# A hybrid attention, SSD and MoE layer: keys stored in group order, and another order of the first loads and products

**Profile.** How to read it: one execution, slowest core, us unless ns; L and a number is a source line. 1 busy time by engine, 2 the same in 40 slices (tenths; PEclk the granted TensorE clock), 3 DMA queues, 4 the chain that set the end, 5 groups by cost and what they waited for, 6 DMA issues and landing times.

```text
span 2249.9 us, 27249 instructions
## 1 busy us (share of the span) xinstructions
PE 2122.2 (94%) x9554; PEld 1652.9 (73%) x9554; DVE 1610.5 (72%) x1605; ACT 1277.0 (57%) x1311; POOL 202.0 (9%) x145
## 2 busy tenths in 40 slices
PE   6999999999999999779999999999999999999991
PEld 4788887677777778667777777777777777777770
DVE  5232234556666644459999989999999999998985
ACT  4243333265555542337777767777777777776761
POOL 0000000011320200000101010000101000101003
PEclk9999999899999999879999999999999999999995
DMA  7221232122220473339999999999999999999975
GB/s 235 75 72 55 71 99 89 62 90 77 82 76 20 154 258 113 145 130 356 364 364 357 366 362 356 364 364 357 353 367 358 359 360 361 366 344 346 374 292 197
DMA packets 236826, 539.22 MB, mean 240 GB/s; under 512 B 12423, under 2 KB 23999, under 8 KB 236704
## 3 DMA queue, kind: packets, MB, share of 16 engines
q1 hardware_dynamic: 222864, 489.60, 60.9%
q0 software_dynamic: 8192, 29.36, 3.5%
q10 hardware_dynamic: 5712, 19.47, 2.2%
HBM read 508.41 MB, written 29.99 MB: 239 GB/s over the span
## 4 chain that ended last, share of the span: by engine, by line
PE 52%; issue 16%; DMA 13%; DVE 12%; ACT 5%; POOL 1%; SPq 0%; DVEq 0%; ACTq 0%; POOLq 0%
PE bank L564 14%; PE bank L565 14%; PE bank L566 14%; DMA raw<-in_w_dram 11%; DVE wlo L553 6%; ACT whi L548 4%; DVE arena L1021 1%; PE bank L1288 1%; PE bank L1319 1%; PE bank L1431 1%; PE bank L1458 1%; PE bank L1941 1%; PE bank L1934 1%; DVE t_lo L1817 1%; POOL raw L1588 1%
## 5 line engine op out<-in xcount | busy, mean ns | idle before, releaser
L553 DVE TENSOR_TENSOR wlo<-raw,whi 128x2048 fp32r<-128x2048 f32 x444 | 1014.0, 2295 | 228.2 <-ACT whi L548 227.1
L548 ACT ACTIVATE whi<-raw 128x2048 fp32r<-128x2048 f32 x444 | 848.7, 1915 | 238.8 <-DMA raw<-in_w_dram 128.7
L564 PE MATMUL bank<-whi,t_hi 128*128 128x512 f32 x1312 | 527.6, 402 | 19.4 <-DVE t_lo L1817 14.6
L566 PE MATMUL bank<-whi,t_lo 128*128 128x512 f32 x1312 | 513.3, 391 | 0.0
L565 PE MATMUL bank<-wlo,t_hi 128*128 128x512 f32 x1312 | 513.2, 391 | 0.0
L564 PEld LDWEIGHTS bank<-whi,t_hi 128*128 128x128 f32 x1312 | 255.2, 195 | 93.4 <-issue 43.9
L566 PEld LDWEIGHTS bank<-whi,t_lo 128*128 128x128 f32 x1312 | 255.2, 195 | 50.5
L565 PEld LDWEIGHTS bank<-wlo,t_hi 128*128 128x128 f32 x1312 | 255.5, 195 | 46.5 <-issue 1.0
L564 PE MATMUL bank<-t_hi,whi 128*128 128x512 f32 x608 | 247.4, 407 | 0.0
L566 PE MATMUL bank<-t_hi,wlo 128*128 128x512 f32 x608 | 240.6, 396 | 0.0
L565 PE MATMUL bank<-t_lo,whi 128*128 128x512 f32 x608 | 240.5, 396 | 0.0
(11 more groups left out here) (248 smaller groups left out, 2067.6 us busy)
## 6 DMA issues: line engine op xcount, KB each, us to landing
raw<-in_w_dram SPq DMA_DIRECT2D x384, 1024.0 KB, 7.2
raw<-in_w_in_dram SPq DMA_DIRECT2D x42, 1024.0 KB, 5.1
y_d<-arena ACTq DMA_DIRECT2D x32, 512.0 KB, 7.4
raw<-in_w_branch_ssm_dram SPq DMA_DIRECT2D x8, 1024.0 KB, 12.1
raw<-in_w_in_dram SPq DMA_DIRECT2D x8, 512.0 KB, 5.3
yt_d<-arena SPq DMA_DIRECT2D x16, 256.0 KB, 2.3
arena<-yt_d SPq DMA_DIRECT2D x4, 1024.0 KB, 9.9
arena<-gate_d SPq DMA_DIRECT2D x2, 2048.0 KB, 11.0
```

What stands on the lines that cost most here:

```text
L548: nc.scalar.activation(whi[:, g.slot], raw[:, g.slot], ACT.Copy).then_inc(hi_done, 1)
L553: nc.vector.tensor_tensor(wlo[:, g.slot], raw[:, g.slot], whi[:, g.slot].bitcast(F32), ALU.subtract).then_inc(lo_done, 1)
L564: nc.tensor.matmul(ps, a_hi, b_hi, start=start, stop=False)
L566: return nc.tensor.matmul(ps, a_lo, b_hi, start=False, stop=stop)
```

**Starting point.**

| | before |
|---|---|
| median of 3 runs, us | 2250.59 (2246.08 to 2256.47) |
| the profiled execution's own time, us | 2251.83 |
| its span, us | 2249.9 |
| PE busy | 2122.2 us (94%) |
| DVE busy | 1610.5 us (72%) |
| ACT busy | 1277.0 us (57%) |
| mean granted TensorE clock | 0.972 |
| DMA, whole span | 539.22 MB, mean 240 GB/s |

**Computes.**

```python
ATTN_GROUPS = ((128, 1), (512, 4), (2048, 16))      # (window, dilation), 8 heads of 64 each; SEQ = 512, D_MODEL = 1024

h = rmsnorm(x, norm_mix[l])
x = x + hybrid_mixer(h, w_in[l], rel_bias, ...)
h = rmsnorm(x, norm_ffn[l])
x = x + moe_ffn(h, router_w[l], router_b[l], w1[l], b1[l], w2[l], b2[l])
return rmsnorm(x, norm_final)

# in hybrid_mixer
proj = h @ w_in
q, k, v, z, xbc, dt_raw, gate_logits = jnp.split(proj, SPLIT_POINTS, axis=-1)
...
# in dilated_window_attention: the sequence is split into `dilation` residue classes
t = t.reshape(b, sub_len, dilation, h, hd).transpose(0, 2, 1, 3, 4)
...
logits = jnp.einsum('znqhd,znkhd->znhqk', qb, kc) * (hd ** -0.5)
...
logits = jnp.where(valid[None, :, None], logits + bias[None, None], -jnp.inf)
```

**Patch.** Keys: the copy out of PSUM writes the keys of the dilated groups sorted by residue class, and the score matmul reads 128 neighbours. Loads: x is the first DMA, ahead of the constants and the small rows; a Sqrt on a constant is ScalarE's first instruction, and the copies of the column rows stand behind the third square. First products: the q panel's first tile waits for t_lo block by block, and the bucket-table matmuls stand behind its second tile. Some semaphores are merged. The diff:

```diff
@@ -377,6 +378,10 @@
             v = row.rearrange("p (t i) -> p t i" if g == 0 else "p (i t) -> p t i", t=TT)
             return v if t is None else v[:, t]
 
+        def in_tiles(ap):
+
+            return ap.rearrange("p (t i) -> p t i", t=TT)
+
         def turned_tiles(ap):
 
             v = ap.rearrange("p (t i) -> p t i", t=TT)
@@ -393,14 +398,14 @@
             wba_v = w_branch_attn.rearrange("a (k p) n -> p (a k) n", p=P)
             wbs_v = w_branch_ssm.rearrange("a (k p) n -> p (a k) n", p=P)
             wo_v = w_out.rearrange("a (k p) n -> p (a k) n", p=P)
+            for half in range(2):
+                sp.dma_start(x_t[:, 2 * half:2 * half + 2], x_rows[:, 2 * half:2 * half + 2]).then_inc(xm_in[half], 16)
             sp.dma_start(cst[:], consts[:, 0:C_END]).then_inc(const_in, 16)
             sp.dma_start(ldrows[0:96], conv_w.rearrange("a j (f p) -> (a j f) p", p=P)).then_inc(cols_in, 16)
             sp.dma_start(ldrows[96:120], conv_b.rearrange("a (f p) -> (a f) p", p=P)).then_inc(cols_in, 16)
             sp.dma_start(ldrows2[0:8], norm_mix.rearrange("a (f p) -> (a f) p", p=P)).then_inc(cols_in, 16)
             sp.dma_start(ldrows2[8:24], gate_bias.rearrange("a (f p) -> (a f) p", p=P)).then_inc(cols_in, 16)
             sp.dma_start(ldrows2[24:40], ssm_norm_w.rearrange("a (f p) -> (a f) p", p=P)).then_inc(cols_in, 16)
-            for half in range(2):
-                sp.dma_start(x_t[:, 2 * half:2 * half + 2], x_rows[:, 2 * half:2 * half + 2]).then_inc(xm_in[half], 16)
             sp.dma_start(hotb, buckets).then_inc(buckets_in, 16)
             def load_panel(i):
@@ -628,12 +633,14 @@
 
 
         def mixer_act(act):
-            act.wait_ge(cols_psum, 1)
-            nc.scalar.activation(cols[:, 0:120], bank[:, 6, 0:120], ACT.Copy)
-            nc.scalar.activation(cols[:, 120:160], bank[:, 7, 0:40], ACT.Copy).then_inc(cols_ready, 1)
+            act.wait_ge(ones_set, 1)
+            nc.scalar.activation(small[:, 172:176], small[:, 168:172], ACT.Sqrt)
             for t in range(TT):
                 act.wait_ge(xm_in[t // 2], 16)
                 if t == TT - 1:
+                    act.wait_ge(cols_psum, 1)
+                    nc.scalar.activation(cols[:, 0:120], bank[:, 6, 0:120], ACT.Copy)
+                    nc.scalar.activation(cols[:, 120:160], bank[:, 7, 0:40], ACT.Copy).then_inc(cols_ready, 1)
                     act.wait_ge(cols_ready, 1)
                 nc.scalar.activation(bank[:, 2 * t:2 * t + 2].rearrange("p a b -> p (a b)"), x_t[:, t], ACT.Square,
                                      accum_out=ms[:, t:t + 1]).then_inc(msq_done, 1)
@@ -673,9 +680,11 @@
                     if f == 12:
                         act.wait_ge(gate_late_saved, 16 * 4)
                     nc.scalar.activation(gate_row(f), bank[:, from_bank], ACT.Identity, bias=col_gb(f)).then_inc(act_out, 1)
+                elif name == "k":
+                    nc.scalar.activation(in_tiles(k_of[i][:, j]), group_tokens(bank[:, from_bank], i), ACT.Copy)\
+                        .then_inc(act_out, 1)
                 else:
-                    dst = {"k": k_of, "v": v_of}[name][i]
-                    nc.scalar.activation(dst[:, j], bank[:, from_bank], ACT.Copy).then_inc(act_out, 1)
+                    nc.scalar.activation(v_of[i][:, j], bank[:, from_bank], ACT.Copy).then_inc(act_out, 1)
 
             for name in ("q", "k", "v"):
                 ahead(order[name, 0] + 1)
@@ -859,6 +868,7 @@
 
 
         def mixer_pool(pool):
+            nc.gpsimd.memset(small[:, 168:172], 1.0).then_inc(ones_set, 1)
             pool.wait_ge(const_in, 16)
             for f in range(16):
                 if f == 9:
@@ -1177,12 +1187,13 @@
                     m = nc.tensor.transpose(bank[:, k, t * P:(t + 1) * P], x_t[:, t, k * P:(k + 1) * P], ident)
                     if t == TT - 1:
                         m.then_inc(ht_psum, 1)
-            pe.wait_ge(ht_lo, KD)
-
-            pe.wait_ge(table_rows_in, 16)
-            for g in range(NG):
-                nc.tensor.matmul(bank[0:HPG, 5 + g, 0:BR], hotb[:, 3 * BR + HPG * g:3 * BR + HPG * g + HPG],
-                                 hotb[:, BR * g:BR * g + BR], start=True, stop=True).then_inc(rel_psum, 1)
+
+            def table_rows():
+                pe.wait_ge(table_rows_in, 16)
+                for g in range(NG):
+                    nc.tensor.matmul(bank[0:HPG, 5 + g, 0:BR], hotb[:, 3 * BR + HPG * g:3 * BR + HPG * g + HPG],
+                                     hotb[:, BR * g:BR * g + BR], start=True, stop=True).then_inc(rel_psum, 1)
+
             def step_sizes():
 
                 pe.wait_ge(dtw_lo, 1)
@@ -1209,6 +1220,8 @@
                     w = gr[k // per]
                     if j == 0 and k % per == 0:
                         pe.wait_ge(lo_done, w.n + 1)
+                    if (name, g, j) == ("q", 0, 0):
+                        pe.wait_ge(ht_lo, k + 1)
                     start, stop = k == 0, k == steps - 1
                     if name == "ssm":
                         start, stop = start and g < 2, stop and g >= 6
@@ -1246,7 +1259,7 @@
             def v_operands(g):
                 return tokens(lambda t, k: group_tokens(t_hi[:, k], g, t), lambda t, k: group_tokens(t_lo[:, k], g, t))
 
-            panel("q", 0, from_h)
+            panel("q", 0, from_h, None, lambda j: table_rows() if j == 1 else None)
             step_sizes()
             panel("k", 0, from_h, lambda j: wait_out(pe, "q", 0, j))
             panel("v", 0, v_operands(0), lambda j: wait_out(pe, "k", 0, j))
@@ -1285,7 +1298,7 @@
                             m = nc.tensor.matmul(bank[:, b0 + t // 2, lo_c:lo_c + hi_k - lo_k], q1,
                                                  k_of[g][rows, hp, lo_k:hi_k], start=True, stop=True)
                         else:
-                            m = nc.tensor.matmul(bank[:, b0, P * t:P * t + P], q1, group_tokens(k_of[g][rows, hp], g, t),
+                            m = nc.tensor.matmul(bank[:, b0, P * t:P * t + P], q1, k_of[g][rows, hp, P * t:P * t + P],
                                                  start=True, stop=True)
                     m.then_inc(s_psum, 1)
...
@@ -1706,9 +1719,9 @@
             for t in range(TT):
                 act.wait_ge(comb_used, TOPK * (t + 1))
                 nc.scalar.activation(bank[:, 2 * t:2 * t + 2].rearrange("p a b -> p (a b)"), resid[:, t], ACT.Square,
-                                     accum_out=ss2[:, t:t + 1]).then_inc(sq2_done, 1)
-            act.wait_ge(rms2_ready, 1)
-            nc.scalar.activation(rstd2, ss2, ACT.Sqrt).then_inc(rms2_ready, 1)
+                                     accum_out=ss2[:, t:t + 1]).then_inc(sq_done, 1)
+            act.wait_ge(rms_ready, 3)
+            nc.scalar.activation(rstd2, ss2, ACT.Sqrt).then_inc(rms_ready, 1)
 
         @block.vector
         def _(dve):
...
```

More of the change, by code:

```diff
@@ L184, in build @@
         comb_used = sem("comb_used")
-        sq2_done, rms2_ready, fin_in, out_ready, out_saved = (
-            sem("sq2_done"), sem("rms2_ready"), sem("fin_in"), sem("out_ready"),
+        fin_in, out_ready, out_saved = (
+            sem("fin_in"), sem("out_ready"),
             sem("out_saved"))
         dve_own = sem("dve_own")
-        late_in, one3_set = sem("late_in"), sem("one3_set")
+        one3_set = sem("one3_set")
         x_t = Region(0, 4096)(TT, D)
@@ L264, in build @@
         gate_d = dram("gate_d", (2, KD, P, SEQ))
+        ones_set = sem("ones_set")
         cols_in, cols_psum, cols_ready = sem("cols_in"), sem("cols_psum"), sem("cols_ready")
@@ L1527, in _ @@
             sp.dma_start(rb, router_b.broadcast_to([P, NE])).then_inc(router_in, 16)
-            sp.dma_start(late, consts[:, C_END:C_ALL]).then_inc(late_in, 16)
+            sp.dma_start(late, consts[:, C_END:C_ALL]).then_inc(router_in, 16)
             def hidden(g, e, c, half):
@@ L1731, in _ @@
             dve.wait_ge(logit_psum, 1)
-            dve.wait_ge(router_in, 32)
+            dve.wait_ge(router_in, 48)
             link(nc.vector.tensor_tensor(logit, bank[:, 0:TT, 0:NE],
@@ L1740, in _ @@
             link(nc.vector.tensor_copy(ixf, ix8[:, :, 0:TOPK]))
-            dve.wait_ge(late_in, 16)
             link(nc.vector.tensor_tensor(hot, bc(iota, [(0, TT * TOPK), (1, NE)]),
@@ L1861, in _ @@
             over_passes(dve, run)
-            dve.wait_ge(sq2_done, TT)
-            nc.vector.tensor_scalar(ss2, ss2, 1.0 / D, EPS, ALU.mult, ALU.add).then_inc(rms2_ready, 1)
-            dve.wait_ge(rms2_ready, 2)
+            dve.wait_ge(sq_done, 2 * TT)
+            nc.vector.tensor_scalar(ss2, ss2, 1.0 / D, EPS, ALU.mult, ALU.add).then_inc(rms_ready, 1)
+            dve.wait_ge(rms_ready, 4)
             link(nc.vector.reciprocal(rstd2, rstd2))
@@ L1880, in _ @@
                 m.then_inc(h2t_psum, 1)
-            pe.wait_ge(router_in, 32)
+            pe.wait_ge(router_in, 48)
             for k in range(KD):
@@ L1889, in _ @@
             pe.wait_ge(mask_ready, 1)
```

(1 more changed line is left out.)

**Outcome.** Faster: a run takes 1.1% less time than it did.

| | before | changed |
|---|---|---|
| median, us | 2248.34 (2245.43 to 2256.47, 4 runs) | 2225.09 (2222.19 to 2228.11, 4 runs) |
| ratio to before, 95% interval | | 0.9894 (0.9866 to 0.9922) |
| ratio, measured once more beside other runs | | 0.9910 (0.9879 to 0.9941) |
| the profiled execution's own time / span, us | 2251.83 / 2249.9 | 2222.19 / 2220.4 |

What follows compares the result with a forecast made beforehand. The prediction took TensorE to be what the kernel waits on in both places. From 2250.6 us it subtracted 6 us for the start and 6.5 us for the scores, giving 2238 us, range 2231 to 2246.

Steps and rivals of the forecast that it cites:

- the start: Start of the mixer, before the first q products: block-wise wait 4.7 us plus loads about 1.3 us, 6 us saved.
- three prices: The savings forecast: 4.7 us for the block-wise wait, about 1.3 us for the loads, 6.5 us for the scores.
- the read of the keys: Score matmuls of the dilated groups: reading neighbours instead of a step of four floats saves 5 to 8 us, counted 6.5.
- records overlap by half, so 40 to 65 ns of issue each: Dilated score matmuls: half the record's excess over 323 and 280 ns is issue time; over 128 records, 5 to 8 us.
- the 4.00 us of the tables: Bucket-table matmuls ahead of the first q product: 4.00 us long, moved behind the second q tile, not removed.
- The block-wise wait: First q products start after t_lo's first step, near 22.9 us instead of 31.6, tables moved: 4.7 us saved.
- The loads: Input first and early root table bring squares and transposes forward 2 to 3 us; second weight half-panel limits this to 1.3.
- Nothing later depends on an absolute time: After the start and the scores: both savings, 6 and 6.5 us, should reach the kernel's end.
- The way to a slower end: Moved tables delay ScalarE's row copies and the k panel; with 9 us waiting and no score gain, near 2254 us; slower: 0.03.

**Why the prediction was off.**

The direction and the places were right. Forecast were 6 us at the start and 6.5 us in the scores, 2238 us in all, from 2231 to 2246; the traces show 9.5 and 15.1 us in these stages, and the kernel took 2225.09 us. Two of the three prices were near. The third, the read of the keys, was put at half of what it measured, and the clock was left out in both places.

**The main cause of the outcome is the read of the keys with a step of four floats by the score matmuls of the two dilated groups.** With the keys alone stored in group order, the kernel ran at 0.9931 (0.9910 to 0.9952) of the time before, 15.5 us of some 23. In the traces a burst of eight score records holds TensorE for 1.09 us in place of 1.98, and the first burst of a group for 1.64 in place of 2.97: 13.3 us over both groups. The stage from the first attention score to the first product behind the attention heads fell from 296.8 to 281.7 us, and in the changed kernel with only the keys put back in token order it was 296.8 again. That it is the read and not the copy or the place of the keys shows in the kernel before with the score read alone changed to a step of two floats (other keys, as many of them): its burst of eight took 1.10 us and the stage 281.9.

**The term that failed: "records overlap by half, so 40 to 65 ns of issue each".** The prediction compared the record's mean duration of 410 ns with 323 ns for a score of the plain group and 280 ns for a transpose, and halved the differences. But the ends of pipelined matmuls are modelled, and half of a duration is not the time that the next one waits. The mean duration went from 410 to 285 ns, half of which is 63 ns; the time from start to start fell by (1.98 - 1.09) / 8 = 111 ns a record in a burst of eight and by (2.97 - 1.64) / 16 = 83 ns in one of sixteen. 104 ns on average over 128 records is 13.3 us; the forecast had 5 to 8. Starts in the trace of before would have given the size: a plain burst of eight, 1792 columns read as neighbours, took 1.72 us, which scaled to the 1024 columns of a dilated one is 0.98 us (an estimate), against the 1.98 us that it took. That makes 1.0 us a burst, where 0.89 was measured.

**A term that was put at nothing: the clock, in both places.** Before, TensorE idled from 21.2 us while VectorE made the low halves of the input (t_lo), and its granted clock fell to 1.2 GHz from 26.3 to 36.5 us. So the bucket tables and the first q products ran at half speed, some 4.4 us lost. The prediction took the 4.00 us of the tables as their price, moved but not changed; at full clock they take 2.10 us. In the changed kernel TensorE idles for 1.7 us and the clock stays full. With the wait for all eight blocks of t_lo put back, and nothing else, the idle time was 6.5 us, the clock fell, and the first score came 7.9 us later: 5.1 us for the later product and 3.0 us for half clock. Likewise the first slow score burst was followed by 3.5 us at half clock before, and by 3.4 us in the changed kernel with only the keys put back, and in none of the six traces of kernels that read neighbours or with a step of two. That is 1.7 us, which with the 13.3 us makes the 15.1 us of the stage.

**The block-wise wait: right.** Forecast were 4.7 us for starting the products behind the first block of t_lo. With the wait for all blocks put back the first product came 5.1 us later, and 0.5 us of that was t_lo's own later start in that execution: 4.6 us. From the first instruction behind t_lo in the kernel before (27.64 us) to that of the changed kernel (22.16 us) it is 5.5 us with the loads; with the 4.4 us of clock that is 9.9 us, against 9.5 seen at the first score. The 0.4 us between them were not traced, and the move of the tables was not run by itself.

**The loads: the bound right, the price near.** The prediction said that the second weight half-panel bounds t_lo, and counted 1.3 us. With the old order of loads and no early Sqrt, the first score came at 97.7 us in place of 96.8: 0.9 us, as the half-panel's split on ScalarE began at 18.09 us in place of 17.11. The end time with the old order, 2224.18 us, cannot be told from 2224.30 us of the changed kernel in the same comparison.

**"Nothing later depends on an absolute time": nearly.** The ratios of the kernel with the keys alone changed (0.9931) and of the one with the start alone changed (0.9965) multiply to 0.9896, against 0.9894 and 0.9910 for both together, so that neither part hides the other within the intervals. But the stage behind the attention has one of two lengths, 83.3 or 86.5 us, by how long the clock is at half there. The trace of before has the short one and both traces of the changed kernel the long one; with the block-wise wait taken away or the loads put back the short one came, with the keys alone or the start alone the long one. What chooses is open.

**The way to a slower end did not come.** The forecast's rival was a k panel that waits because the tables' copies come later. From 31 to 90 us TensorE was busy for 58.32 of 59 us in the changed kernel, and the missing 0.68 us is its wait for a copy of the step sizes, which is as long in the kernel before.

**What to carry to other kernels.**

For a small fp32 matmul as here (64 partitions, 128 columns), store the moving operand so that it is read as neighbours, or at most with a step of two; sort it in the copy out of PSUM, which took 597 ns either way here. Price a small matmul from the start of its burst to the start of the next instruction, not from the duration of its record. And look at the granted clock behind each idle time of TensorE: the wait that ends it may cost more behind it (here 5.1 us of waiting brought 3.0 us more at half clock).

**What the runs showed of the hardware.**

The cost of a step is not in proportion to it: eight score records took 1.09 us with neighbours, 1.10 us with a step of 8 bytes, and 1.98 us with a step of 16 bytes; 12 bytes were not run. A slow read also went with a fall of the granted clock: it was at half within 1 us behind the first burst of sixteen slow records in the 4-dilated group, in both of the traces that have such reads (right behind 210.51 us before, and behind 200.76 us with the keys put back in the changed kernel), though TensorE was busy throughout there. Behind the same burst in the 16-dilated group it stayed full, and why is open. In the expert stage, whose code was the same in all kernels but for merged semaphores, eight traces ran from 1254.6 to 1269.2 us, so that a difference of two traces there says little of a change of 10 us.
